# Refill order in three stages, second norm reordered, and three moves around the router and the last scatter

**Profile.** One profiled execution on the slowest core, in us unless ns is written; L12 is line 12 of the kernel. 1 busy time (PEld: TensorE's weight loads), 2 busy tenths in 40 slices (PEclk: granted clock), 3 DMA queues, 4 the chain that ended last, 5 costly groups with the idle time before them and its releaser, 6 DMA issues.

```text
span 1206.4 us, 17783 instructions
## 1 busy us (share of the span) xinstructions
PE 1133.8 (94%) x7116; PEld 566.3 (47%) x7117; DVE 382.8 (32%) x771; ACT 255.7 (21%) x375; POOL 121.0 (10%) x98
## 2 busy tenths in 40 slices
PE   7999999998999999999999999999999989999986
PEld 7978887984334333333333333333343333333432
DVE  7987955436212111111112121111221221211112
ACT  7655344545201100000101010000110110100002
POOL 7442234432000000000000000000000000000000
PEclk9999999998999999999999999999999999999999
DMA  8643334978999999999999999989999999999996
GB/s 264 248 144 102 108 120 140 396 268 316 428 429 428 429 432 430 428 430 432 426 426 432 427 432 428 435 355 428 427 434 432 424 428 432 428 432 428 428 424 249
DMA packets 44780, 444.24 MB, mean 368 GB/s; under 512 B 5532, under 2 KB 5576, under 8 KB 24264
## 3 DMA queue, kind: packets, MB, share of 16 engines
q1 hardware_dynamic: 44744, 443.74, 88.9%
HBM read 442.67 MB, written 1.05 MB: 368 GB/s over the span
## 4 chain that ended last, share of the span: by engine, by line
PE 52%; DMA 40%; DVE 6%; ACT 1%; issue 1%; SPq 1%; POOLq 0%; DVEq 0%; ACTq 0%
DMA expert_ring<-in_w_dram 29%; PE ps L1834 23%; PE ps L1498 13%; DMA odd_up<-in_w_dram 10%; PE ps L1857 7%; PE ps L1866 2%; PE ps L1818 2%; PE ps L1592 1%; DVE w_lo L982 1%; PE ps L1712 1%; PE ps L1687 1%; DVE expert_ring L1095 1%; ACT front_ring L916 1%; PE ps L1842 1%; DVE odd_down L1134 0%
## 5 line engine op out<-in xcount | busy, mean ns | idle before, releaser
L1834 PE MATMUL ps<-expert_ring,front_ring 128*64 128x512 f32 x1264 | 290.0, 612 | 27.8 <-DMA expert_ring<-in_w_dram 26.8
L1834 PEld LDWEIGHTS ps<-expert_ring,front_ring 128*64 128x64 f32 x1264 | 90.7, 141 | 214.3 <-issue 171.5
L1418 DVE TENSOR_SCALAR front_ring<-ps 128x512 f32<-128x512 f32 x32 | 22.1, 692 | 412.8 <-PE ps L1760 412.8
L1834 PE MATMUL ps<-odd_up,front_ring 128*64 128x512 f32 x512 | 116.6, 609 | 7.3 <-DMA odd_up<-in_w_dram 7.0
L1857 PE MATMUL ps<-expert_ring,front_ring 128*64 128x512 f32 x528 | 117.4, 595 | 3.3 <-DMA expert_ring<-in_w_dram 1.7
L614 POOL TENSOR_TENSOR w_lo<-front_ring,w_hi 128x512 fp32r<-128x512 f32 x68 | 104.1, 1535 | 150.9 <-ACT w_hi L674 150.7
L912 ACT ACTIVATE front_ring<-front_ring 128x512 f32<-128x512 f32 x32 | 20.1, 629 | 451.3 <-DVE front_ring L1418 451.3
L1857 PE MATMUL ps<-odd_down,front_ring 128*64 128x512 f32 x496 | 110.1, 595 | 1.3 <-DMA odd_down<-in_w_dram 0.5
L641 POOL TENSOR_TENSOR odd_up<-front_ring,expert_ring 128x512 f32<-128x512 f32 x1 | 1.3, 1264 | 916.1 <-ACT front_ring L950 916.1
L674 ACT ACTIVATE w_hi<-front_ring 128x1024 fp32r<-128x1024 f32 x68 | 71.2, 1055 | 45.6 <-PE ps L1498 43.9
L1435 DVE CAST front_ring<-bias_rows 128x64 bf16 (+1 forms) x31 | 6.0, 195 | 234.5 <-PE ps L1857 234.5
(11 more groups left out here) (255 smaller groups left out, 1329.2 us busy)
## 6 DMA issues: line engine op xcount, KB each, us to landing
expert_ring<-in_w_dram SPq DMA_DIRECT2D x56, 2048.0 KB, 23.8
expert_ring<-in_w_dram SPq DMA_DIRECT2D x26, 4096.0 KB, 23.4
odd_up<-in_w_dram SPq DMA_DIRECT2D x14, 4096.0 KB, 25.0
odd_down<-in_w_dram SPq DMA_DIRECT2D x14, 4096.0 KB, 22.8
h<-in_w_dram SPq DMA_DIRECT2D x16, 1024.0 KB, 26.6
front_ring<-in_w_dram SPq DMA_DIRECT2D x16, 1024.0 KB, 25.8
front_ring<-in_w_in_dram SPq DMA_DIRECT2D x28, 512.0 KB, 4.2
odd_up<-in_w_dram SPq DMA_DIRECT2D x4, 2048.0 KB, 20.7
```

What stands on the lines that cost most here:

```text
L1418: nc.vector.tensor_scalar_min(as_banks(glu), h_pair[:, :, :, 0], LIMIT).then_inc(glu_ready, 1)
L1834: last = nc.tensor.matmul(ps[64 * j:64 * j + 64, 4 + c, :], src[:, k, :], by_eights(unit, c, j), start=(k == 0), stop=False)
```

**Old kernel.**

| | value |
|---|---|
| median of 3 runs | 1208.49 us |
| profiled execution, its own time | 1208.2 us |
| its span in the trace | 1206.4 us |
| TensorE matmuls busy | 1133.8 us (94%) |
| VectorE busy | 382.8 us (32%) |
| ScalarE busy | 255.7 us (21%) |
| DMA, mean over the span | 368 GB/s, 444.24 MB |
| chain that ended last | PE 52%, DMA 40%, DVE 6% |
| DMA share and rate, 785 to 790 us | 0.73, 311 GB/s |
| DMA share and rate, 790 to 795 us | 0.36, 75 GB/s |

**Reference program.**

```python
h = h + jnp.concatenate([moba_o, hg_o], axis=-1) @ w_out[l]
h = h + cross_attention(rmsnorm(h, ln_x_g[l]), mem, ln_mem_g[l], wq_x[l], wkv_x[l], wo_x[l])
h = h + moe_ffn(rmsnorm(h, ln_moe_g[l]), w_router[l], b_router[l], w1[l], b1[l], w2[l], b2[l])
return rmsnorm(h, ln_f_g)

def moe_ffn(xn, w_router, b_router, w1, b1, w2, b2):   # 32 experts, top 4
    logits = xt @ w_router + b_router
    top_v, top_i = lax.top_k(logits, TOP_K)
    gates = softmax(top_v)
    # per expert e, for its tokens only:
    hcat = xb @ w1[e] + b1[e]                          # w1[e] is 1024 x 2048
    act = glu * sigmoid(1.702 * glu) * (lin + 1.0)     # even and odd columns, clamped
    y = act @ w2[e] + b2[e]                            # w2[e] is 1024 x 1024
    # out[token] += gate * y
```

**Patch.** In the refill list: the load of the extra up unit of expert 1 that waits for `h` to be placed goes behind the second down half; the order that changed once at expert 16 now changes at 6 and at 10. In the second norm: the rows of the second token tile are scaled before all four gains, low parts 0 and 2 are made before 1 and 3, TensorE turns both tiles before the last `X_V1` piece, 26 dummy transposes are gone, and `X_Q0` starts at two low parts instead of three. The negative maximum is computed after the choice of experts. `place_rows(0)` moves from ahead of the router matmuls to behind them, where 16 dummy transposes stood. The last scatter is written into both arms of the branch on the last expert's count.

```diff
--- before.py
+++ after.py
@@ -469,11 +469,11 @@
                 sp.dma_start(bias_f[rows, 2 * D:3 * D], b2[0]).then_inc(bias_loaded, 16)
             sp.wait_ge(piece_used, len(PIECES))
             load_down(0, 0, 1)
-            sp.wait_ge(h_placed, 2)
-            load_extra(1, 1)
             sp.wait_ge(xo_done, XH)
             sp.wait_ge(router_done, 1)
             load_down(1, 1, 1)
+            sp.wait_ge(h_placed, 2)
+            load_extra(1, 1)
             sp.wait_ge(ranked, 1)
             for t in range(TT):
                 sp.wait_ge(part_ready[t], 2)
@@ -502,7 +502,7 @@
                 sp.wait_ge(down_used, e * 4 + 4)
                 load_whole_down(e + 2, odd)
 
-            deep = NE // 2
+            deep, near = 6, 10
             for n in range(2):
 
                 sp.wait_ge(up_used, n + 1)
@@ -529,12 +529,19 @@
                     refill_down(pair * 2 + odd, odd)
 
             refill_shared(deep, 0)
-            with sp.Fori(0, (NE - 4 - deep) // 2) as pair:
+            with sp.Fori(0, (near - deep) // 2) as pair:
                 for odd in range(2):
                     refill_first_units(pair * 2 + (deep + odd), odd)
                     refill_middle(pair * 2 + (deep + odd), odd)
+                    refill_down(pair * 2 + (deep + odd), odd)
                     refill_shared(pair * 2 + (deep + 1 + odd), 1 - odd)
-                    refill_down(pair * 2 + (deep + odd), odd)
+
+            with sp.Fori(0, (NE - 4 - near) // 2) as pair:
+                for odd in range(2):
+                    refill_first_units(pair * 2 + (near + odd), odd)
+                    refill_middle(pair * 2 + (near + odd), odd)
+                    refill_shared(pair * 2 + (near + 1 + odd), 1 - odd)
+                    refill_down(pair * 2 + (near + odd), odd)
 
 
             def refill_halves(e, odd):
@@ -810,10 +817,8 @@
             split_weights(AT[X_V1, 2], AT[X_Q0, 0])
             norm_stats(2, 1, h, in_rows(hn), residual_added(0))
             split_weights(AT[X_Q0, 0], AT[X_Q0, 2])
-            split_rows(2, pair_a, (0, 1))
-            split_weights(AT[X_Q0, 2], AT[X_Q0, 3])
-            split_rows(2, pair_a, (2, 3))
-            split_weights(AT[X_Q0, 3], AT[X_Q1, 0])
+            split_rows(2, pair_a, range(4))
+            split_weights(AT[X_Q0, 2], AT[X_Q1, 0])
             act.wait_ge(piece_used, done_count(X_V1))
             nc.scalar.activation(Vx[:, :, GW:2 * GW], banks(4, 6), ACT.Copy).then_inc(group_kept, 1)
             split_weights(AT[X_Q1, 0], AT[X_Q1, 3])
@@ -1211,20 +1216,20 @@
                                 split_weights(AT[X_V1, 2], AT[X_V1, 2] + 1)
                 if norm == 2:
                     split_weights(AT[X_V1, 3], AT[X_V1, 3] + 1)
-                norm_gain(norm, 0)
-                norm_rows(norm, 1, h, hn)
-                if norm == 2:
-                    norm_gain(2, 1)
-                    split_weights(AT[X_Q0, 0], AT[X_Q0, 2])
+                    norm_rows(2, 1, h, hn)
+                    split_weights(AT[X_Q0, 0], AT[X_Q0, 1])
+                    for n in range(4):
+                        norm_gain(2, n)
+
                     rows_lo(pair_a, 0, 11)
+                    rows_lo(pair_a, 2, 13)
+                    split_weights(AT[X_Q0, 1], AT[X_Q0, 2])
                     rows_lo(pair_a, 1, 12)
-                    norm_gain(2, 2)
-                    norm_gain(2, 3)
-                    split_weights(AT[X_Q0, 2], AT[X_Q0, 3])
-                    rows_lo(pair_a, 2, 13)
                     rows_lo(pair_a, 3, 14)
-                    split_weights(AT[X_Q0, 3], AT[X_Q1, 0])
+                    split_weights(AT[X_Q0, 2], AT[X_Q1, 0])
                 else:
+                    norm_gain(norm, 0)
+                    norm_rows(norm, 1, h, hn)
                     for n in range(1, 4):
                         norm_gain(norm, n)
 
@@ -1298,7 +1303,6 @@
                     ins.then_inc(top_found, 1)
             link(ins)
             dve.wait_ge(top_found, 2)
-            nc.vector.tensor_scalar(ntop[:, :], top8[:, :, 0], -1.0, None, ALU.mult).then_inc(router_max, 1)
             link(nc.vector.tensor_copy(idx8f[:, :, :], idx8[:, :, :]))
             link(nc.vector.tensor_tensor(hits,
                                          iota_s[:, 0:NE].unsqueeze(1).unsqueeze(3).to_broadcast([P, TT, NE, TOPK]),
@@ -1307,6 +1311,7 @@
             with nc.allow_low_precision("a sum of at most one 1"):
                 nc.vector.tensor_reduce(sel[:, :, :], hits, axis=AX_X, op=ALU.add).then_inc(chosen, 1)
             dve.wait_ge(chosen, 1)
+            nc.vector.tensor_scalar(ntop[:, :], top8[:, :, 0], -1.0, None, ALU.mult).then_inc(router_max, 1)
 
             dve.wait_ge(ranked, 1)
             link(nc.vector.scalar_tensor_tensor(out=posm[:, :, 0:NE],
@@ -1535,7 +1540,7 @@
 
                 for p in range(4):
                     if split_before is not None and p in (0, 2):
-                        pe.wait_ge(pair_ready, split_before + (3 if p == 0 else 4))
+                        pe.wait_ge(pair_ready, split_before + (2 if p == 0 else 4))
                     feature_piece(g, p, bank, pair)
 
             pe.wait_ge(consts_ready, 2)
@@ -1663,15 +1668,9 @@
                         last.then_inc(rows_done, 1)
             token_piece(X_V1, 2, 4, pair_b)
             turn_rows(2, 0, hn)
-            token_piece(X_V1, 3, 4, pair_b)
             pe.wait_ge(residual_ready, 4)
             turn_rows(2, 1, hn)
-            for _ in range(26):
-
-                nc.tensor.transpose(ps[:, 2, 0:P], ident[:, :], ident[:, :])
-
-
-
+            token_piece(X_V1, 3, 4, pair_b)
             whole_group(X_Q0, 2, pair_a, split_before=10)
 
             def more_queries(p):
@@ -1774,8 +1773,6 @@
             pe.wait_ge(residual_ready, 8)
             place_rows(1)
             turn_rows(3, 1, hn)
-            pe.wait_ge(hnT_ready, 10)
-            place_rows(0)
             pe.wait_ge(hnT_ready, 12)
             pe.wait_ge(router_loaded, 32)
             pe.wait_ge(masks_ready, 9)
@@ -1793,9 +1790,7 @@
                 pe.sem_inc(free, 1)
             pe.wait_ge(loop_zeroed, 2)
 
-            for _ in range(16):
-
-                nc.tensor.transpose(ps[:, 4, 0:P], ident[:, :], ident[:, :])
+            place_rows(0)
             pe.wait_ge(chosen, 1)
             nc.tensor.matmul(ps[:, 7, P:P + NE], before_b[:, :], sel[:, 0, :], start=True, stop=True)
             nc.tensor.matmul(ps[:, 7, P + NE:P + 2 * NE], ones_b[:, :], sel[:, 0, :], start=True, stop=False)
@@ -2005,19 +2000,25 @@
             down_of_last(0, e, b_pick, actT, lambda: turn_act_of(e + 1))
             pe.wait_ge(actT_ready, e + 3)
             turn_gated(pickg_turned)
-            ahead = pe.mark_branch_hint_location()
             pe.wait_ge(y_ready, e + 2)
             down_of_last(2, e + 1, b_pick_last, actT_last, lambda: scatter_previous(e + 1))
             turn_gated(pickg_turned)
             count = pe.value_load(tab[0:1, 0, bass.ds(e + 1, 1)], min_val=0, max_val=T)
-            pe.br_cond(count <= SLOTS, "no_more_last", "more_last").branch_hint(ahead)
-            with nc.body("more_last", valid_engines=bass.OrderedEngineSet([pe.engine])):
+            def last_scatter():
+                pe.wait_ge(y_ready, NE + 1)
+                pe.wait_ge(sgT_ready, NE + 1)
+                scatter(sgT, y_sb, scattered, tile0_scattered)
+
+            pe.br_cond(count > SLOTS, "far_last", "usual_last")
+            with nc.body("usual_last", valid_engines=bass.OrderedEngineSet([pe.engine])):
+                last_scatter()
+                pe.br("all_scattered")
+            with nc.body("far_last", valid_engines=bass.OrderedEngineSet([pe.engine])):
                 further_blocks(count, pair, 2, e + 1, b_pick_last, 1)
-                pe.br("no_more_last")
-            nc.switch_bb("no_more_last")
-            pe.wait_ge(y_ready, NE + 1)
-            pe.wait_ge(sgT_ready, NE + 1)
-            scatter(sgT, y_sb, scattered, tile0_scattered)
+                last_scatter()
+                pe.br("all_scattered")
+            nc.switch_bb("all_scattered")
+
```

**After the run.** The edit hardly moved the run time (-0.41%).

| | before | after |
|---|---|---|
| median of 20 runs each | 1208.08 us | 1203.57 us |
| ratio, 95% interval | | 0.9959 (0.9949 to 0.9968) |
| span of the profiled execution | 1206.4 us | 1201.7 us |

The ratio is about 5.0 us on 1208, between 3.9 and 6.2 us by its interval (the two medians are 4.5 us apart). The change makes the kernel faster, by about half of the forecast sum.

What follows compares the result with a forecast made beforehand. From about 300 us on the weight stream was taken to bound the kernel. A closed hole of 5.1 us plus 3.0, 0.7, 0.1 and 0.4 us summed to 9.3 us, giving 1199.3 us, between 1196.3 and 1203.5.

Steps and rivals of the forecast that it cites:

- this hole: Weight stream near 784 to 814 us, at 355 GB/s: the middle stage should close it, gaining 5.1 us.
- some 4 us of backlog: Load queue at the earlier switch: about 4 us of loads remain when first units are held, growing before expert 10.
- the rest shifts the start of the stream: Claim that the remaining gains move the weight stream's start: second norm 3.0 us, placing h 0.7, negative maximum 0.1.
- the 3.0 us for the second norm: Second norm: the queries start near 211.8 us instead of 214.75, gaining 3.0 us.
- Placing h behind the router matmuls: Router: placing h no longer delays its matmuls, which wait for a gain instead; about 0.7 of 1.72 us gained.
- The negative maximum: Its move after the choice of experts: 0.1 us gained, an estimate, as its successor may meet the same delay.
- The last scatter: Kernel end: 0.4 us gained of the 0.90 us issue gap before this scatter.
- The strongest way to slower: Queue drains in four middle experts, 3 us each; half clock into queries, 3 us; about 1214 us; slower 0.03.

**Why the forecast of faster held and its sum was nearly twice too large.**

**The main cause of the measured outcome** is that the weight stream no longer runs dry at a change of its refill order. The forecast put 5.1 us on this hole, and it was right in mechanism and size. Between 785 and 795 us the kernel before moved 311 and 75 GB/s; after the change it moved 423 and 455 GB/s there. With the refill order alone the kernel took 1204.18 us against 1208.72 (ratio 0.9962, interval 0.9949 to 0.9975); with everything else but it, 1209.47 us (1.0001, 0.9981 to 1.0020). In the traces of the kernel before and of the changed kernel expert 1 starts at the same time (320.84 and 320.89 us), while the last weight piece is used at 1193.60 before and 1188.51 after: 5.1 us, won inside the stream. Single executions differ by up to 2.5 us in this stretch, but not across one line: from the start of expert 1 to the last weight piece, every kernel with a hole took 872.8 us or more (four kernels), and every one without took 868.7 us or less (four kernels).

**The reason given for it held.** In the late order everything for an expert is issued within 3 us, when TensorE has finished the next expert's up part, 26.6 us apart. At the moment of the switch the down refill is held back by that same wait, with nothing issued for 25.5 us (the forecast has 25.8, which runs to the end of the second issue), and the loads in flight do not last so long: the last of them had landed 24.2 us after its issue, and the rate had fallen to 311 GB/s from 785 us on, before the last bytes were in. The middle stage lets the down refill go about 11 us after that issue. Switching at expert 6 without that stage left a hole at 495 to 505 us and the time at 1209.40 us; putting the stage at experts 16 to 19 closed the hole near 790 us and gave 1204.17 us. So it is the stage, at either place. The forecast also reckoned that some 4 us of backlog would be left when the first units are held back, and that it would grow before expert 10. Both came out: the 2 MB load issued at 472.57 us landed 10.9 us later, of which its own bytes are 4.9 us at 430 GB/s, so 6.0 us lay ahead of it; and the last load issued at a switch took 24.2 us to land when issued at 473.86 and 34.6 us at 580.52. No slice between 300 and 1140 us fell below 426 GB/s.

**The step that failed is "the rest shifts the start of the stream", above all the 3.0 us for the second norm.** The query projection did start over 3 us earlier: the first head scores came at 225.8 us instead of 229.2. But TensorE then stood still for 3.0 us before the turned probabilities at 235.28. The clean measure of the term is the time between the two residual adds around this part. It was 74.3 us in four kernels with the old second norm, 73.6 us in the execution with everything but the refill order, and 75.1 us in the changed kernel. So the reordering is worth 0.7 us and not 3.0, and in the changed kernel's execution half clock took 1.5 us more: the turn took 1.12 us and the 24 matmuls behind it 3.92, at a granted 0.50, against 0.66 and 2.87 in the execution that kept 1.00. The fall of the clock did not come in both, although TensorE had stood still for 3.02 and 2.99 us.

The term was priced to the first matmul that got its operand sooner and not followed to the next wait. That wait belongs to ScalarE, which takes its work in order: it stood waiting for the first piece of the output weights, and the exponentials that TensorE needed were behind it. The piece was in the queue behind 2 MB prefetches for expert 0, in a stretch where the stream moves 370 to 480 GB/s. It was issued at 218.52 us after and landed 12.2 us later; before, it was issued at 220.99 and landed 10.0 us later. So 2.5 us of earlier issue brought its arrival 0.3 us forward, and ScalarE began on it at 230.83 us after and at 231.06 before. (The chain of waits ends this load at 227.11 and names no releaser for the 3.7 us behind; the landing time and the next run do.) When the four prefetches were moved behind the second to fifth of these pieces, the first landed after 6.3 us and that turn came at 230.7 us, but a later piece was now 17.7 us under way and the kernel took 1206.85 us. So the order of the loads of the output weights sets the pace there: shown for these two orders. An order that serves both ends was not tried, so what the 3 us would then be worth stays open.

**Placing h behind the router matmuls** was put at 0.7 us, and it is 0.7: from the residual add on the chain to the start of the copy that VectorE makes of the router's products 9.0 us before, 8.3 after.

**The negative maximum** was put at 0.1 us, with the remark that its successor may meet the same delay. It met more of it. VectorE's row (start, us, line) in the kernel before:

```profile
285.38 0.85 DVE L1301 TENSOR_SCALAR ntop<-top 128x2 f32<-128x2 f32 x1
```

and after:

```profile
285.96 1.54 DVE L1306 CAST idx8f<-idx 128x16 f32<-128x16 uint32 x1
```

GpSimd's row of the same time, before:

```profile
281.86 4.35 POOL L627 TENSOR_TENSOR front_ring<-odd_up,front_ring 128x1024 bf16<-128x1024 f32 x2 [1.23 <-ACT front_ring L876]
```

and after:

```profile
283.14 4.33 POOL L634 TENSOR_TENSOR front_ring<-odd_up,front_ring 128x1024 bf16<-128x1024 f32 x2 [1.23 <-ACT front_ring L881]
```

Both small operations end with GpSimd's pair: 286.23 and 286.21 us before, 287.50 and 287.47 after. The operation is not the cost; whichever comes first waits for GpSimd. The Trainium skill, "GPSIMD Engine Reference", Key points, says that GpSimd shares its SBUF interfaces with VectorE, with contention for a VectorE instruction that runs in a 2-port mode or has two SBUF inputs. The traces agree as far as they go: the operations ahead (with a PSUM source, or the top-8 search) were not held. That the two held ones, with one SBUF input each, ran in a 2-port mode is not shown. From the start of that copy to the first gather the path grew from 5.5 to 6.1 us, and this cast is the reason. So placing h and this move together gave 0.16 us: from the residual add to the first gather 14.55 us before and 14.39 after.

**That expert 1 started at the same time** in the two executions is in part chance. Expert 0's up matmuls took 13.95 us after and 15.72 before, since the granted clock was back at 1.00 from 294 us, against 296 us before. That is no effect of the change: three more kernels with the old front had 15.86, 13.95 and 16.11 us there, and the new front had 15.74 us in the kernel with everything but the refill order. Counted from the first residual add, expert 1 started after 121.0 us before (120.9 to 122.7 in the three others), 120.6 after, and 119.9 with everything but the refill order: 0.4 to 1.1 us sooner, where the forecast had 3.8, and within what the executions differ.

**The last scatter** was put at 0.4 us of a gap of 0.90. The gap is 0.14 us now (1191.24 to 1191.38), but behind it ScalarE's table load, ready only at 1193.06, ends last, so 0.3 us came through up to the last scaled rows (7.57 us from the last weight piece, 7.86 before); the stores behind it took 0.7 us longer in this one execution. The old form varies between executions: its gap was 1.86 us in the kernel with the refill order alone, and those 7.86 us were between 7.68 and 9.23 in four more traces of kernels with it, while all three traces with the new form have 7.57. So 0.4 was a fair size; what of it reaches the end is within the spread of the stores, 4.9 to 5.6 us over these traces.

**The strongest way to slower**, a queue drained in every middle expert with half clock into the queries, did not come: the middle experts ran at 26.6 us each with the stream full. Half clock did come, but 20 us later, in one of two executions, for about 1.5 us.

The likeliest time was 1199.3 us (1208.49 less the sum of 9.3 is 1199.2) and the median is 1203.57, at the very end of the range to 1203.5 (0.07 us past it). The range was cut too close for a sum of which only the first term was one whole wait at the bottleneck.

**What to carry to other kernels.**

When a list of refills is issued in order by one engine, look at each change of the order for the moment at which buffers are free and their load stands behind a wait for something later; here a stage that issues the held load first closed the hole and cost nothing that was measured. A lead won ahead of a stream is worth its time only if every load that the lead runs into also comes sooner: follow it to the next wait, through engines that take their work in order, before it is added to a sum. When a small operation shows a long time, see which other engine's operation ends at the same instant before moving it.

**What the runs showed of the hardware.**

The stream held 426 to 435 GB/s in every slice of 30 us for 840 us on this single core. The Trainium skill, "DMA: Bandwidth & Descriptors", Bandwidth, gives 425 GB/s for 16 MB with the other core of the pair idle; the traces agree, slightly above.

A cast of 16 elements per partition took 1.54 us beside GpSimd and 0.16 us in the kernel before, where GpSimd had just ended.

A load of 512 KB landed 6.3 us after its issue with no 2 MB load issued in the 14 us before it, 12.2 us after with two of them issued 6.2 and 0.6 us before it, and 17.7 us after with five issued in the 20 us before it.

TensorE's granted clock fell after 3.02 us of idle time, with full rate before it (mean 0.64 from 235 to 236 us, 0.50 from 236 to 238), in the changed kernel; the turn and the 24 matmuls behind it took 1.5 us longer than in the kernel with everything but the refill order, which had 2.99 us of idle time at the same place and kept 1.00.
